# Encoder layer on eight cores: weight loads moved ahead of a spectrum store, table loads spread between weight loads, and a norm row kept in PSUM

## The edit

Three edits. In the opening, SyncE issues the loads of raw pieces 4 to 7 before it waits for and stores spectrum piece 14, where it did so before piece 15. In the projection, SyncE issues pieces 8 to 13 in pairs between the seven table loads, where all tables came first; and ScalarE rounds the identity before it makes the high parts of block 2, where it did so after. In each unit's norm task, VectorE writes the norm row over the PSUM bank that holds the sums, and reads it there, where it used an SBUF tile.

```diff
@@ opening, tiles @@
-        norm_row = s.sb("norm_row", [1, UNIT])
@@ opening, sync @@
                     m = 2 * u + j
-                    if m == 2 * UNITS - 1:
+                    if m == 2 * UNITS - 2:
                         w.load(sp, RAW, 2 * RAW)
                     sp.wait_ge(combined, m + 1)
                     sp.dma_start(a["spectra"][o, 2 * (c // UNIT) + j], G[:, m % 2, :, :, :]).then_inc(g_stored[m % 2], 16)
@@ opening, vector, task "norms" @@
-                    links.link(dve.scalar_tensor_tensor(norm_row[:, :], misc_ps[0:1, 0:UNIT], 1e-6,
+                    norm_row = misc_ps[0:1, 0:UNIT]
+                    links.link(dve.scalar_tensor_tensor(norm_row, norm_row, 1e-6,
                                                         hy_bias_rows[o][:, c:c + UNIT], ALU.add, ALU.mult))
-                    dve.scalar_tensor_tensor(lag0, lag0_row[:, :], 0.5, norm_row[:, :], ALU.mult, ALU.add
+                    dve.scalar_tensor_tensor(lag0, lag0_row[:, :], 0.5, norm_row, ALU.mult, ALU.add
                                              ).then_inc(norm_kept, 1)
@@ projection, sync @@
+            w.load(sp, 2 * RAW, 2 * RAW + 2)
             sp.dma_start(taps[:, :, :], a["conv_w"]).then_inc(tables, 16)
             sp.dma_start(tap_bias[:, :], a["conv_b"]).then_inc(tables, 16)
+            w.load(sp, 2 * RAW + 2, 2 * RAW + 4)
             sp.dma_start(key_mask[:, :], a["key_mask"].partition_broadcast(P)).then_inc(tables, 16)
             sp.dma_start(seam[:, :], a["seam"].partition_broadcast(P)).then_inc(tables, 16)
+            w.load(sp, 2 * RAW + 4, 2 * RAW + 6)
             for e in range(2):
                 sp.dma_start(sink_sb[e * OWN:(e + 1) * OWN, :], a["sink"][e].partition_broadcast(OWN)
                              ).then_inc(tables, 16)
             sp.dma_start(gain[:, :], a["mix_g"]).then_inc(tables, 16)
-            w.load(sp, 2 * RAW, 2 * w.n)
+            w.load(sp, 2 * RAW + 6, 2 * w.n)
@@ projection, scalar @@
+            act.activation(ident_r[:, :], consts["ident"][:, :], ACT.Copy).then_inc(ident_ready, 1)
             for n in range(2, SLOTS):
                 w.high(act, n)
-            act.activation(ident_r[:, :], consts["ident"][:, :], ACT.Copy).then_inc(ident_ready, 1)
```

## The computation

```python
h = layer_norm(x, ln0_g, ln0_b)
proj = h @ w_in[l]                      # 2048 columns in, q, k, v and three Hyena parts out
attn = windowed_gqa(q, k, v, rel_bias, sink[l])
kf = implicit_filters_fft(S, ...)       # filters divided by the sum of their absolute taps, then rfft
hyo = hyena(hy, conv_w[l], conv_b[l], kf, hy_bias[l])
mix = group_rms_norm(jnp.concatenate([attn, hyo], -1), mix_norm_g[l]) @ w_out[l]
h = layer_norm(alpha * h + mix, ln1_g[l], ln1_b[l])
ffn = peer(h, peer_wq[l], peer_subkeys[l], peer_u[l], peer_v[l])
h = layer_norm(alpha * h + ffn, ln2_g[l], ln2_b[l])
```

## Where the time went without the edit

| | us |
|---|---|
| runs | 974.36, 1024.62, 970.44 (median 974.36) |
| profiled execution, its own time | 980.99 |
| its span on the slowest core (core 6) | 979.4 |
| spans of all cores | 961.3 to 979.4 |
| busy PE / DVE / ACT / POOL | 576.7 / 647.1 / 262.4 / 231.3 |

### Its profile

The page is one execution under the profiler, slowest core; times in us unless marked ns, Lnnn a source line. Parts: engine busy times, 40 slices in busy tenths (PEclk is TensorE's granted clock), DMA queues, the critical chain, the costliest instruction groups (busy, mean ns, idle before and its releaser), DMA issues.

```text
span 979.4 us, 9994 instructions; the slowest of 8 cores (961.3 to 979.4 us)
## 1 busy us (share of the span) xinstructions
PE 576.7 (59%) x2922; PEld 450.6 (46%) x2922; DVE 647.1 (66%) x942; ACT 262.4 (27%) x495; POOL 231.3 (24%) x180
## 2 busy tenths in 40 slices
PE   7978879999999998999998772000000000000245
PEld 5767668888777776788873551000000000000121
DVE  5869855654545545748674536987798779877842
ACT  2757644433433435430010211210011001100011
POOL 2545540000000000028561022341113111415410
PEclk8999999999999999999999986555555555555577
DMA  7646358655445336659549979999999999999994
GB/s 208 171 133 176 132 162 231 195 153 162 139 130 162 115 110 176 173 174 323 187 141 322 335 255 335 335 339 349 344 341 346 342 333 337 351 341 343 337 338 167
DMA packets 40969, 238.55 MB, mean 244 GB/s; under 512 B 5449, under 2 KB 10889, under 8 KB 28628
## 3 DMA queue, kind: packets, MB, share of 16 engines
q0 software_dynamic: 9968, 134.22, 39.7%
q1 hardware_dynamic: 30948, 103.70, 35.0%
HBM read 227.95 MB, written 9.96 MB: 243 GB/s over the span
## 4 chain that ended last, share of the span: by engine, by line
DMA 34%; PE 11%; DVE 5%; issue 4%; POOL 1%; DVEq 0%; ACT 0%; SPq 0%; POOLq 0%; ACTq 0%
DMA expert_pair_work<-peer_uv,picks 12%; DMA expert_pair_w_out<-peer_uv,picks 7%; DMA expert_pair_x<-peer_uv,picks 5%; DMA expert_pair_v<-peer_uv,picks 5%; PE banks L781 5%; DMA w_out_rows_dft<-peer_wq 4%; PE banks L1371 3%; DVE expert_sums L2063 3%; PE banks L1569 1%; PE banks L2073 1%; POOL expert_pair_work L1966 0%; PE banks L1493 0%; POOL expert_pair_w_out L1966 0%; DVE expert_pair_w_out L2008 0%; PE banks L1743 0%
## 5 line engine op out<-in xcount | busy, mean ns | idle before, releaser
L272 PE MATMUL banks<-ones_sb 128*128 128x128 f32 x86 | 13.5, 308 | 292.5 <-DVE expert_sums L2063 292.5
L272 PEld LDWEIGHTS banks<-ones_sb 128*128 128x128 f32 x86 | 11.8, 214 | 298.6 <-issue 298.6
L324 PE MATMUL banks<-h0T_split,in_w_split 128*128 128x512 f32 (+1 forms) x320 | 121.6, 380 | 8.2 <-DVE in_w_split L147 7.6
L147 DVE TENSOR_TENSOR in_w_split<-raw_weights,in_w_split 128x1024 fp32r<-128x1024 f32 x86 | 101.8, 1221 | 34.8 <-ACT in_w_split L141 34.3
L326 PE MATMUL banks<-h0T_split,in_w_split 128*128 128x512 f32 (+1 forms) x320 | 120.9, 378 | 0.0
L325 PE MATMUL banks<-h0T_split,in_w_split 128*128 128x512 f32 (+1 forms) x320 | 120.7, 377 | 0.0
L141 ACT ACTIVATE in_w_split<-raw_weights 128x1024 fp32r<-128x1024 f32 x88 | 89.3, 1053 | 33.3 <-DMA raw_weights<-w_in 26.7
L1432 POOL TENSOR_TENSOR products<-products,imaginary_part 128x512 f32<-128x512 f32 x15 | 19.1, 1272 | 315.8 <-DVE products L1413 315.5
L2008 DVE SCALAR_TENSOR_TENSOR expert_pair_work<-expert_pair_work,h 128x2048 f32<-128x2048 f32 x27 | 61.8, 2290 | 39.7 <-DMA expert_pair_work<-peer_uv,picks 39.7
L2031 ACT ACTIVATE expert_weights<-expert_dots 128x1 f32<-128x1 f32 x60 | 12.1, 202 | 263.2 <-DVE expert_pair_work L2008 118.1
L1966 POOL DMA_INDIRECT expert_pair_work<-peer_uv,picks x27 | 38.6, 1428 | 146.0 <-DVE expert_sums L2063 125.5
(11 more groups left out here) (312 smaller groups left out, 1218.9 us busy)
## 6 DMA issues: line engine op xcount, KB each, us to landing
raw_weights<-w_in SPq DMA_DIRECT2D x88, 512.0 KB, 5.6
spectra<-spectrum_piece SPq DMA_DIRECT2D x16, 512.0 KB, 3.6
filter_spectrum<-spectra SPq DMA_DIRECT2D x16, 512.0 KB, 8.0
h<-x SPq DMA_DIRECT2D x4, 1024.0 KB, 14.8
w_out_rows<-w_out SPq DMA_DIRECT2D x4, 1024.0 KB, 13.7
wq_in_Y<-peer_wq SPq DMA_DIRECT2D x4, 1024.0 KB, 13.9
wq_in_w_out<-peer_wq SPq DMA_DIRECT2D x4, 1024.0 KB, 23.4
w_pairs<-f_w SPq DMA_DIRECT2D x8, 256.0 KB, 7.5
```

The costliest lines, as they stand in the source:

```text
L147: engine.tensor_tensor(self.part(i, 1), self.raw[:, i % RAW, :], self.part(i, 0).bitcast(F32), ALU.subtract).then_inc(self.lo_ready[i % 2], 1)
L272: pe.matmul(bank[:, 0:P], ones[:, :], ones[:, :], start=True, stop=True)
L324: pe.matmul(out, hi, xs[:, 0, k, 0:cols], start=k == 0, stop=False)
```

## Measured

New time over old: 0.9964, so close to no change.

The changed kernel takes 968.25 us (median of 18 runs) against 973.6 us for the kernel before (18 runs); the ratio is 0.9964, with a 95% interval of 0.9949 to 0.9979. Of 973.6 us that is 3.5 us less, with 2.0 to 5.0 us inside the interval. The forecast was 3.3 us less and 971 us.

The account below looks back on a forecast made before the run. Raw weights that come late were taken to bound the kernel at the opening's end and the projection's start; 3 us at block 4 plus 0.3 for the norm row, 974.4 - 3.3, gave about 971 us, range 965 to 977.

Parts of the forecast that it names:

- late raw weights bound the kernel where the opening ends and the projection begins: Opening's last unit and first 20 us of the projection: the kernel is bound by raw weights that come late.
- an earlier issue takes the wait for block 2: Start of the projection: pieces 4 to 7 issued earlier remove TensorE's 2.6 us wait and probably the low clock behind it.
- some 3 us pass on to the end: Past 160 us TensorE is almost never idle up to the mixing, so the 3.3 us should reach the end.
- block 4's weights would set the new limit: Projection: landing weights still set block 4, which starts near 156.3 and not at 159.44; 3 us gained.
- pieces 8 and 9 gain by not standing behind the seven tables: Projection's load queue: pieces 8 and 9 leave about 3 us earlier, no longer behind seven small table loads.
- the tables' later place costs nothing: Projection: the tables land later, but VectorE first uses them at 170.95 us, so no time is lost.
- the norm row in PSUM is worth 0.3 us: Opening's last unit: the 2.15 us row operation falls toward 0.4; TensorE waited only some 0.3 us for it, counted as 0.3.
- rounding the identity first puts ScalarE's activation table load out of the way of the high parts: Projection's entry: the 1.28 us table load falls under the identity's rounding; high parts begin near 141 and not at 143.56.

## Review

### Why the prediction came out right, and which of its steps did not hold

The main cause of the 3.5 us (ratio 0.9964, 0.9949 to 0.9979) is that the second four raw weight pieces (a weight block is two pieces, so these are blocks 2 and 3) are issued before the last but one spectrum store is waited for. With that edit alone, the stretch from GpSimd's first weight split in the opening to ScalarE's first convolution of the projection fell from 60.7 to 57.4 us in the mean of the cores, as with the whole change (57.7), and the kernel measured 0.9969 (0.9938 to 1.0001). With only that edit taken out of the change, the stretch was back at 60.6 us and the kernel measured 1.0006 (0.9967 to 1.0045). The intervals of these two ratios are too wide for the times alone to settle it; the stretches, uncertain by some 0.6 us each, do.

- **That late raw weights bound the kernel where the opening ends and the projection begins, and that an earlier issue takes the wait for block 2: right.** The four loads went out at 128.6 us on the slowest core and not at 135.8, a landing no longer held ScalarE, and its first high part came 1.5 us after the entry of the projection (GpSimd's first operation there), not 4.45 (mean of cores). TensorE had no wait for block 2 and no low clock behind it: 1.00 from 147 to 152 us, where it was 0.66.
- **That some 3 us pass on to the end, since TensorE is hardly idle afterwards: right.** From the first convolution to the mixing's first transform all kernels took 234.5 to 235.3 us, whatever lead they brought. Behind that only the whole time speaks, and its 3.5 us (2.0 to 5.0) agree.
- **That block 4's weights would set the new limit, with a start near 156.3 and 3 us gained there: wrong in place and size, and the sum came out by luck.** On the slowest core block 4 started at 151.35 us without a wait, and TensorE waited 3.34 us for block 6 at 163.7, with the clock at 0.83 in the ten us around it. In the mean of the cores block 4 started 6.6 us earlier than before, counted from the first split, block 6 only 4.3 and block 8 only 3.0. The gain was forecast at half its size, and a loss of 3.6 us that was not forecast took the other half.
- **That pieces 8 and 9 gain by not standing behind the seven tables: right. That the tables' later place costs nothing: wrong.** Piece 8 was read 20.5 us after the first split with the tables spread, and 23.5 us after it with all of them in front. But the prediction looked only at when the tables are used. That was safe: VectorE used the first at 165.9 us without a wait. What counts is which weights stand behind the tables in the queue. With the tables spread, piece 12 was issued at 148.9 and read at 159.6, while DMA moved 32 GB/s from 151 to 155 us. With all tables in front again the stretch took 57.8 us, against 57.7 with them spread, and the wait was for block 4. With all tables behind piece 15 it took 54.6 us and TensorE's waits fell from 2.8 to 0.6 us. So the spreading moved a wait and gained nothing that these runs can tell; the time of the whole kernel with the late tables, 0.9948 (0.9918 to 0.9977), is not resolved from the changed kernel's. The Trainium skill, in "DMA: Bandwidth & Descriptors", section "Two DMAs through the same engine are not ordered", says that within one queue of one DMA engine descriptors start in order but are pipelined. By that rule weights queued behind tables start after them, and the traces agree: the wait was for block 4 with the tables in front, for block 6 with them spread, and nearly gone with them behind piece 15. Why a few small loads hold the large ones for some 5 us stays open.
- **That the norm row in PSUM is worth 0.3 us: too small, though the time cannot show it.** With the row alone in PSUM the time was 0.9984 (0.9952 to 1.0016). The operation went from 2.15 to 0.41 us in the last unit. The 0.3 us were read from one core, whose clock was at the lower of its two levels just then (0.51 of full). At full clock TensorE does wait for the old row, 1.1 us on the one core that showed it, and from the first split to the last spectrum piece it took 9.1 us there against 7.7 on four cores with the row in PSUM; at the lower clock it took 9.4 to 9.6 against 9.4. In two runs the mean over cores was 0.7 and 0.9 us shorter (9.1 and 9.0 against 9.8), partly because fewer cores had a low clock, which is not shown to be the row's doing. The prediction also looked at the last unit alone: ahead of it, between the third unit and the first split, the row gave 0.4 us more on every core (64.4 to 64.5 us against 64.9 to 65.0).
- **That rounding the identity first puts ScalarE's activation table load out of the way of the high parts: not so once the pieces are early.** The load still took 1.28 us right after the entry, in front of the first high part: 1.34 us from entry to high part without that edit, 1.50 with it. Only with the pieces late did the same order save some 1.2 us on that path (3.27 against 4.45), and nothing of it reached the first convolution.
- **Not foreseen: SyncE was itself on the stage boundary.** It had four loads and a store to issue after the last but one piece, and on four of the eight cores of the kernel before the projection began 2.5 to 3.4 us after the last piece; with the early issue it began after 1.6 us on every core.

The gains of the parts do not seem to add up: 3.3 us for the early pieces alone and some 1.4 us for the row alone make 4.7 in the stretch, and together, with the tables spread, it is 3.0; the difference is not clear of the noise of the means. That the tables' hold on the queue takes back what either part brings fits it: with the tables moved behind piece 15 the stretch is 6.1 us shorter than before.

### What to carry to other kernels

An issuing engine's program order is a schedule: put a load in front of a wait that it does not depend on, above all when the wait stands just before a stage boundary that the same engine must cross. When one load is moved up, look for the next load that cannot follow, and judge small loads by what stands behind them in the queue as much as by when they are used. A wait read on one core can be hidden there by a low clock: read it on several before it goes into the sum.

### What the runs showed of the hardware

A VectorE operation on a single row of 256 elements took 2.15 us beside GpSimd's weight split when both its inputs lay in SBUF, and 0.41 us when one lay in PSUM. The time did not vanish: the next VectorE operation with two SBUF inputs, the split of 128x1024, then took 2.53 us where it had taken 1.19:

```profile
130.74 1.19 DVE L147 TENSOR_TENSOR in_w_split<-raw_weights,in_w_split 128x1024 fp32r<-128x1024 f32 x1
```

GpSimd's two splits took 5.63 us where they had taken 6.03. The Trainium skill, in "SBUF — State Buffer", section "Who interferes with whom", says that a VectorE instruction with two SBUF inputs contends with a GpSimd instruction that reads SBUF, and one with at most one SBUF input outside the 2-port modes does not; both operations agree with it. Here the moved cost fell on an operation that held nothing up: the pieces whose loads follow it had landed before ScalarE came for them.

SyncE's issue of a load is not of one length: four weight loads took 2.12 us on one core and 3.50 on another in the kernel before, and the two smallest tables took 1.15 us together in one order and 4.18 in the other.
